# Moving ScalarE's norm activations, weight casts, extra expert tiles and scatters inside a two-layer decoder trunk

### What is the reference?

```python
# layer 0: Conformer convolution mixer; layer 1: sliding-window attention mixer
u = h @ w_in + b_in
y = u[..., :d] * sigmoid(u[..., d:])                 # GLU
y = depthwise_conv(y, w_dw) + b_dw                   # width 31, causal
y = silu(layer_norm(y, ln_g, ln_b))
mix = y @ w_out + b_out                              # the projection of layer 0
h = layer_norm(ALPHA * h + mix, ...)

def hier_moe(h, ...):                                # after each mixer
    # top-1 of 4 groups, then top-2 of the 8 experts in it; 32 experts, D 2048, F 256
    hid = silu(x @ w1[e]) * (x @ w3[e]) * gate[:, e]
    out = sum_e hid @ w2[e]
h = layer_norm(ALPHA * h + ffn, ...)
```

### What was edited?

ScalarE's two halves of SiLU for tile `i + 1` are put on either side of the copies for tile `i - 1`. Nine experts instead of eight of layer 0 are cast ahead. Of the 27 thirds, 18 are issued during the convolution (21 before) and 9 alternate with the 10 casts for Q/K/V; the four loads of the projection's weights go from block 2 to blocks 3, 6, 9 and 12. The further tiles stand among experts 4 to 30 instead of among the last ones. The scatter of a tile is issued ahead of the weights for the tile 5 later. SyncE's read of a kept expert also waits for its first third.

```diff
-CVT = ([5 + (27 * i + 13) // 8 for i in range(8)], [5 + (27 * i + 13) // 8 for i in range(8)])
+CVT = ([5 + (27 * i + 13) // 9 for i in range(9)], [5 + (27 * i + 13) // 8 for i in range(8)])
 NY = 4
+CONV_CASTS = 18
...
             order.append(('e', e))
-            if NEXP - 1 - NOV[l] <= e < NEXP - 1:
-                order.append(('x', e - (NEXP - 1 - NOV[l])))
+            while e >= 4 and len(order) - e - 1 < (e - 3) * NOV[l] // 27:
+                order.append(('x', len(order) - e - 1))
...
+    THIRDS = [[('e', l, k, c) for k in range(len(CVT[l])) for c in range(3)] for l in range(2)]
+    casts = THIRDS[0][:CONV_CASTS]
     for i in range(10):
-        cast_no['q', i] = n
-        n += 1
...
+        casts += THIRDS[0][CONV_CASTS + i:CONV_CASTS + i + 1] + [('q', i)]
+    casts += THIRDS[1]
+    cast_no = {k: n for n, k in enumerate(casts)}
...
-        def norm_out(i):
+        def norm_out(i, halves):
...
-            for h in range(2):
+            for h in halves:
                 act.wait_ge(v_nrm.sem, v_nrm.at[i, h])
...
                 if l == 0 and i + 1 < len(tiles):
-                    norm_out(i + 1)
+                    norm_out(i + 1, (0,))
                 if i > 0:
                     turn_out(i - 1)
                     logits_out(i - 1)
+                if l == 0 and i + 1 < len(tiles):
+                    norm_out(i + 1, (1,))
                 row_std((l, i), n)
...
                 gather(i + AHEAD)
-                load_expert(l, i + NSLOT)
                 pool.wait_ge(a_y.sem, a_y.at[l, i, 2])
                 pool.wait_ge(v_ye.sem, v_ye.at[l, i, 3])
                 pool.indirect_dma_start(out=ysc[l][:, :], ...
+                load_expert(l, i + NSLOT)
...
             if j >= 2:
                 keep(0, *todo.pop(0))
-                if j % 2 == 1:
+                if j % 3 == 2 and j > 2:
                     keep(0, *todo.pop(0))
...
-                for q in range(4):
+            for q in range(4):
+                if j == 3 + 3 * q:
                     pool.dma_start(out=wpr[0][:, q * 4:(q + 1) * 4, :] ...
-        while todo:
-            keep(0, *todo.pop(0))
         for i in range(NT[0]):
+            if todo:
+                keep(0, *todo.pop(0))
             keep_q(i)
...
-            sp.wait_ge(*r_cv.of(cast_no['e', l, k, 1]))
-            sp.wait_ge(*r_cv.of(cast_no['e', l, k, 2]))
+            for c in range(3):
+                sp.wait_ge(*r_cv.of(cast_no['e', l, k, c]))
```

More of the change, by code:

```diff
@@ L394, in build @@
             weights_in[l, i] = (h, got[h])
[L397 to L401, removed]
-            n += 1
-    for i in range(10):
-        cast_no['q', i] = n
[L405 to L409, removed]
+    THIRDS = [[('e', l, k, c) for k in range(len(CVT[l])) for c in range(3)] for l in range(2)]
+    casts = THIRDS[0][:CONV_CASTS]
+    for i in range(10):
+        casts += THIRDS[0][CONV_CASTS + i:CONV_CASTS + i + 1] + [('q', i)]
+    casts += THIRDS[1]
+    cast_no = {k: n for n, k in enumerate(casts)}
     JG = [(j, g) for j in range(NJ) for g in range(4)]
@@ L916, in projection @@
             if l == 0:
-                norm_out(0)
+                norm_out(0, (0, 1))
             for i, (c0, n) in enumerate(tiles):
```

### What does the profiler show before the change?

One profiled execution on the slowest core, in us unless ns is written; L12 is line 12 of the kernel. 1 busy time (PEld: TensorE's weight loads), 2 busy tenths in 40 slices (PEclk: granted clock), 3 DMA queues, 4 the chain that ended last, 5 costly groups with the idle time before them and its releaser, 6 DMA issues.

```text
span 2883.6 us, 40533 instructions; the slowest of 8 cores (2830.0 to 2883.6 us)
## 1 busy us (share of the span) xinstructions
PE 1820.7 (63%) x15753; PEld 1216.5 (42%) x15753; DVE 1091.4 (38%) x1584; ACT 908.5 (32%) x1288; POOL 465.5 (16%) x573
## 2 busy tenths in 40 slices
PE   1959996888515343767644887779925335676720
PEld 1747773344314243555531333335524334455520
DVE  0636563645512111222226554545451111222258
ACT  1648886445102111222212334532112111222210
POOL 1000000000132121344300000000023112333300
PEclk9979997888758676899876997569967677888865
DMA  8599989942589998878984776969778998978877
GB/s 118 84 151 130 132 122 144 150 135 95 115 149 228 218 197 197 194 170 191 206 270 175 197 197 113 133 130 166 201 134 168 215 208 202 217 171 192 185 276 262
DMA packets 105148, 500.46 MB, mean 174 GB/s; under 512 B 45225, under 2 KB 45865, under 8 KB 54162
## 3 DMA queue, kind: packets, MB, share of 16 engines
q0 software_dynamic: 81136, 311.50, 62.5%
q1 hardware_dynamic: 23826, 186.37, 18.7%
HBM read 903.09 MB, written 206.55 MB: 385 GB/s over the span
## 4 chain that ended last, share of the span: by engine, by line
PE 42%; another core or an unknown queue 16%; DMA 15%; DVE 9%; issue 7%; ACT 7%; POOL 1%; DVEq 0%; SPq 0%; ACTq 0%; POOLq 0%
PE ps L682 8%; PE ps L693 6%; PE ps L722 5%; PE ps L631 5%; PE ps L551 5%; PE ps L553 4%; DMA wex<-w 4%; PE ps L532 2%; DMA xs<-xe 2%; DMA ysc<-y,g_idst 2%; ACT z L889 2%; DMA tbl<-g_rec,g_row 2%; DVE lnst L1130 2%; DMA hrow<-hbt 1%
## 5 line engine op out<-in xcount | busy, mean ns | idle before, releaser
L682 PE MATMUL ps<-xT,wex 128*128 128x128 bf16 x6208 | 411.7, 233 | 276.0 <-DMA wex<-w 255.9
L682 PEld LDWEIGHTS ps<-xT,wex 128*128 128x128 bf16 x6208 | 403.2, 106 | 312.5 <-issue 302.7
L693 PE MATMUL ps<-wex,hid 128*128 128x512 bf16 x776 | 228.2, 447 | 179.7 <-DVE hid L1340 173.9
L1348 DVE TENSOR_SCALAR y<-ps,g_tabs 128x512 f32<-128x512 f32 x194 | 143.2, 749 | 456.3 <-DMA ysc<-y,g_idst 359.3
L960 ACT ACTIVATE y<-ps,g_tabs 128x512 f32<-128x512 f32 x194 | 129.6, 687 | 433.9 <-DMA ysc<-y,g_idst 359.2
L852 ACT ACTIVATE z<-ps,cf_sb 32x300 bf16<-32x300 f32 x256 | 236.2, 923 | 32.0 <-PE ps L532 29.5
L1340 DVE TENSOR_TENSOR hid<-ps,sa 128x256 bf16<-128x256 f32 x97 | 41.2, 424 | 486.7 <-ACT sa L953 448.7
L667 PE MATMUL ps<-cb_sb,xg 128*128 128x128 bf16 x1552 | 113.5, 222 | 163.2 <-DMA xg<-hrow,g_itok 144.9
L693 PEld LDWEIGHTS ps<-wex,hid 128*128 128x128 bf16 x776 | 78.0, 109 | 289.7 <-issue 240.7
L1093 DVE SCALAR_TENSOR_TENSOR Y<-ps,cf_sb,fs 32x300 bf16<-32x300 f32 x256 | 134.8, 526 | 154.8 <-ACT fs L866 151.5
L953 ACT ACTIVATE sa<-ps 128x256 f32<-128x256 f32 x97 | 37.3, 384 | 464.8 <-PE ps L682 240.9
(11 more groups left out here) (209 smaller groups left out, 2575.6 us busy)
## 6 DMA issues: line engine op xcount, KB each, us to landing
wex<-w POOLq DMA_DIRECT2D x144, 1024.0 KB
wbf<-w POOLq DMA_DIRECT2D x48, 1024.0 KB, 20.4
wex<-wbf SPq DMA_DIRECT2D x16, 3072.0 KB
hres<-rt SPq DMA_DIRECT2D x17, 1024.0 KB, 6.8
wsl<-win POOLq DMA_DIRECT2D x16, 1024.0 KB, 13.8
rt<-xe SPq DMA_DIRECT2D x9, 1024.0 KB, 7.5
cq_h<-hres SPq DMA_DIRECT2D x9, 1024.0 KB, 10.6
cq_ya<-ysc SPq DMA_DIRECT2D x9, 1024.0 KB, 6.9
```

Of the source, the lines that this page charges most:

```text
L682: m = pe.matmul(PH_[:, c:c + 128], lhsT=w13[:, kc, c:c + 128], rhs=xt[:, kc, :], start=(kc == 0), stop=(kc == NJ - 1))
L693: m = pe.matmul(PS[4 + q][:, :], lhsT=hd[:, f, :], rhs=w2[:, f, q * 512:(q + 1) * 512], start=(f == 0), stop=(f == 1))
L1348: dve.tensor_scalar(out=YS[l][g % NY][:, q * 512:(q + 1) * 512], in0=PS[4 + q], scalar1=R[l]["tabs"][:, t, 2:3], scalar2=None, op0=ALU.mul ...
```

### How long did it take before?

| what | value |
|---|---|
| median of 3 runs | 2873.38 us |
| profiled execution | 2884.65 us, span of its slowest core 2883.6 us (all cores: 2830.0 to 2883.6) |
| PE, DVE, ACT, POOL busy | 63%, 38%, 32%, 16% |
| the chain that ended last | PE 42%, another core or an unknown queue 16%, DMA 15%, DVE 9%, issue 7%, ACT 7% |
| idle before VectorE's result evictions (L1348), ended by the scatter | 359.3 us of 456.3 |
| idle before the experts' first matmuls (L682), ended by weights | 255.9 us |
| experts of layer 0, layer 1: first matmul to last scatter | 858 to 1485 us, 2187 to 2764 us |
| tiles in these stages | 50 and 47 |
| casts of kept experts on GpSimd's queue (L1512), from issue to landing | median 20.4 us |

### Faster or slower?

Faster: a run takes 2.6% less time than it did.

The changed kernel takes 2805.01 us (median of 4 runs, 2790.66 to 2869.8) where the kernel before, timed with it, takes 2887.65 us (4 runs, 2861.96 to 2908.01). In some executions the cores of one die run at a lower granted clock and the time is longer (2869.8 us here); ratios and means over "undisturbed" runs leave these out, medians of times hold them. The ratio is 0.9735, 95% interval 0.9681 to 0.979: 2.65% faster, about 76 us. The prediction was 2790 us.

A forecast was written before the change was run, and what follows sets the result against it. Stages have different limits: TensorE in the convolution, a SiLU path in layer 0's projection, DMA engines or TensorE by turns in the experts. 25 - 13 + 50 + 30 = 92 us, cut to 83: 2790 us, range 2735 to 2850.

The forecast's parts named there:

- 25 for the convolution: Convolution of layer 0: spreading the projection loads over blocks 3 to 12 gives back about 25 of a 30.7 us wait.
- 13 lost by the norm split: Projection of layer 0: splitting SiLU's halves costs about 1.5 us more for each of 9 tiles, 13 us lost.
- 50 and 30 for the experts of the two layers: Expert stages: spreading the further tiles evens out DMA and TensorE limits, 50 us off layer 0, 30 us off layer 1.
- the stretches between the stages: From projection to first expert matmul, and from layer 0's experts to layer 1's projection: predicted saving 0 us each.
- imperfect overlap: Whole kernel: the summed gain of 92 us was cut to 83 us for this.
- the wait was placed at block 2: Convolution: TensorE's one 30.7 us wait for input weights, at block 2, where four projection loads stand ahead in GpSimd's queue.
- Three more casts: Projection of layer 0: they should cost nothing, as the DMA share falls to 0.3 before this stage ends.
- 4.4 us of new wait against 3 us of old slack: Projection of layer 0: SiLU's second half now stands behind the logits copy, about 1.5 us more per tile.
- 8 for the ninth kept expert: Experts of layer 0: one more kept expert saves some 8 us of DMA time.
- DMA work fills about 600 of the 660 us: Experts of layer 0: how much of the time DMA work takes, given with the 50 us taken off.
- forecast as a helper in both layers: Experts: scatters no longer wait behind a whole expert's weights; counted within the 50 and 30 us, no size of its own.
- Layer 1 has the same pattern: Experts of layer 1: same two ways of running as layer 0, with fewer further tiles, 30 us off.

### Why was the prediction right, and where it was not?

The time forecast, 2790 us, and the direction were right, but the sum hit in part by luck. Its terms (25 for the convolution, 13 lost by the norm split, 50 and 30 for the experts of the two layers) make 92 us; by stages the profiled executions differ by 78.8. The misses were 14.5 us too pessimistic on the norm split and 15.5 and 19.5 us too optimistic on the experts; 6 us came from the stretches between the stages, which had been put at nothing, and 9 us had been cut for "imperfect overlap" with no row behind them.

**The main cause.** The gain is the DMA queue put in better order, in two places. The first is the convolution, where one edit has the largest effect of all that were undone: in the kernel before, four loads of the projection's weights, 2048 KB each, stood in GpSimd's queue ahead of the input weights of a later block, and TensorE stood still for 30.7 us. With those four loads alone put back at block 2 the convolution took 370.2 us (344.6 changed, 370.9 before) and the kernel 2832.14 us, with 27.2 us more in the mean span of the cores. The second place is the experts of both layers, 45.0 us shorter together (595.7 to 561.2 and 565.0 to 554.5), where DMA time is the limit once the tiles are spread (share 0.98 and 0.96). With the further tiles alone put back among the last experts they took 15.1 and 4.5 us longer; with eight instead of nine experts of layer 0 cast ahead, 14.4 us longer in layer 0.

**The convolution: forecast 25 us, measured 26.3.** Right in mechanism and size, but for one detail: the wait was placed at block 2, where the four loads are issued, and it stands ahead of block 4, the first whose input weights are issued behind them. Most of the wait came back as time because TensorE was the limit in the rest of the stage: from 200 to 440 us in the kernel before (core 0) it was busy for 240.00 of 240 us at a granted clock of 1.00. The spread loads cost a little of it: from 200 to 410 us in the changed kernel it was busy for 204.55 of 210 us at a share of the DMA engines of 1.01. The Trainium skill, "DMA: Bandwidth & Descriptors", section "Two DMAs through the same engine are not ordered", says that within one queue of one DMA engine descriptors start in order. The 33.8 us wait that comes back with the loads agrees with it. By the Trainium skill, "DMA: Bandwidth & Descriptors", section "Issuing engines are not separate DMA queues", transfers of all issuing engines run on the same 16 DMA engines. No run here moved these loads to another queue.

**Three more casts: forecast free, and they were.** With three moved out of the convolution, six more than before stand behind it. The DMA share of the projection of layer 0 rose from 0.55 to 0.82. With both halves of SiLU ahead of the copies again, and the casts kept, the share was 0.80 and the stage took 256.9 us, as before the change.

**The norm split (ScalarE's second half of SiLU for the next tile behind its copies for the tile before): forecast 13 us lost, measured 1.5 us gained.** The failed step is "4.4 us of new wait against 3 us of old slack". By TensorE's timeline the new wait is 3.75 us, and the old one shrinks from 3.16 to 0.39 us, 2.8 us less: this leaves 1.0 us against, not 1.5. What the sum left out is what runs right behind a wait. The eight transposes and the small bias matmul behind the old wait took 1.94 and 0.60 us and now take 1.11 and 0.38, 1.05 us less, which cancels it. The quarter of the tile behind the wait is the slow one in both kernels (5.47 us before, 5.31 after, 3.63 for the others). So the tile went from 27.3 to 27.2 us, and with the split undone the stage took 256.9 us against 255.4. That is luck too: the loop of before, through VectorE's statistics and both halves of SiLU, and the new one, through TensorE's own work, the logits and the second half, happen to have nearly the same length (27.3 and 27.2 us). The granted clock shows the slow stretches: 0.50, the low level of 1.2 GHz, over the eight transposes behind the old wait (637.0 to 638.8 us), 0.65 and 0.68 over the 16 matmuls behind the wait in the two kernels, and 1.00, the high level of 2.4 GHz, in the quarters after them. In the whole stage it was 0.88 before and 0.92 after. The Trainium skill, "TensorE: Matmul & The Clock Gate", section "Wait — 56ns, not 53.3ns?", gives 215.7 ns from one 512-column matmul to the next at the high level. In the trace 16 of them take 3.63 us with the last one's own length in it, at most 227 ns each, which agrees.

**The experts of layer 0: forecast 50 us, of it 8 for the ninth kept expert; measured 34.5, with 14.4 for the ninth.** The direction held: the DMA share of the stage rose from 0.93 to 0.98 in the median. The failed step is "DMA work fills about 600 of the 660 us". The stage is shorter than that on every core (577.5 to 628.0 us), and over the stage itself DMA share times length was 563 of 595.7 us in the median of the cores, so 33 us stood idle and not 60. After, it is 551 of 561.2: by the medians idle time fell by 23 us and DMA work by 12, which makes 35. This split is not firm: by the mean of the cores DMA work is 552.6 us in both kernels, and all of the gain is idle time. For the ninth expert alone both agree on 10 to 11 us of DMA work, where 8 were forecast.

**The scatters: forecast as a helper in both layers; shown as one only with the old order.** With the scatters alone put back the stages took 559.8 and 551.6 us, no longer than after. The 359.3 us that the result evictions waited for scatters before looked like the largest loss of the kernel, but with the new order such waits cost nothing: putting the scatters back brought 140 us of them back on core 0 (840 to 1410 us) and took 58 us off TensorE's wait for weights, and the median stage was no longer. With the old order the scatters' place was worth 6.9 us in layer 1; in layer 0 it was worth 14.3 us on core 0 (share 0.82 in a late window, 0.94 with the scatters ahead) and 11.0 on core 3, but cores 6 and 7 were 17.0 and 10.9 us shorter without it, and the median did not move. Which of this is the scatters' place and which the spread between executions is not shown. At the end of layer 0 the scatters ahead give about 3 us: from the last start of the experts' first matmul to the next projection it takes 444.6 to 445.2 us in every kernel with the scatters ahead, 447.2 to 449.6 with them behind. With the new order all of that lies in the last tile (3.1 us from the last start of the experts' first matmul to that of their second, 5.9 with the scatters behind), where the evictions of the tile before wait for a scatter.

**The experts of layer 1: forecast 30 us, measured 10.5.** The failed step is "Layer 1 has the same pattern". The pattern is the same but the gap was smaller and only half closed: DMA share times length was 524 of 565.0 us before and 530 of 554.5 after. Idle time fell from 41 to 24.5 us, and the same data (116 MB a core) cost 6 us more DMA time, as far as a share with two digits tells (half a unit of its last digit is 2.8 us). Why 24.5 us stay idle there was not tried.

**Whether the parts make up the whole.** With the order and the scatters undone, layer 0 still took 20.4 us less than before (575.3 against 595.7) in the median, more than the 14.4 us of the ninth expert. The difference lies on the two slow cores of the profiled execution before: over cores 0 to 5 the medians are 578.4 and 593.2 us, 14.8 apart, and there the ninth expert is worth 16.4 (576.7 against 560.2). By the mean span of the cores over the undisturbed runs, order and scatters together cost 22.6 us when undone, the projection's loads 27.2, the ninth expert 15.6 and the norm split 2.4: 67.8 us, where the whole change is 58 to 64. So nothing is left over, within the spread of some us. Why cores 6 and 7 were slow in that one execution is open; their late window, 1260 to 1320 us, had a DMA share of 0.62 and 0.72, and 0.99 and 0.98 with order and scatters undone.

### What carries over to other kernels?

When a queue is filled in program order, place each large transfer by its deadline: four early loads that nobody needed for more than 300 us cost 26 us because one urgent load stood behind them. In a stage where one kind of tile is bound by transfers and another by TensorE, interleave them evenly rather than in two phases, and compute the most that this can give as the stage's length minus its DMA share times length, over several cores and over exactly the stage. Idle time in front of an eviction is no measure of a gain: first ask what the engine would wait for if that wait were gone.

### What did the runs show of the hardware?

The busy share of the DMA engines says little about bytes. In the convolution, where many transfers are casts from memory to memory, a share of 1.01 carried 135 GB/s; among the experts, where the weights end in SBUF, 0.98 carried 217 GB/s, both on core 0 of the changed kernel. Which property of the transfers makes the difference was not tried. The stretch in the convolution, of the changed kernel and then of the kernel before:

```profile
240.00:360.00 120.00, 116.39 (x900) 86.13 (x899) 74.06 (x94) 95.66 (x113) 7.44 (x14) 0.97 1.01 135
240.00:360.00 120.00, 120.00 (x951) 89.94 (x949) 73.71 (x101) 100.22 (x117) 6.87 (x13) 1.00 0.99 131
```

And full DMA engines do not slow TensorE by themselves: before the change it is busy there for 120.00 of 120 us at a share of 0.99, and the projection of layer 0 has the same length at a DMA share of 0.55 and of 0.80.
